# RWKV-7 triangular inverse: the level masks move from GpSimd to VectorE, and four loads are untied from a fifth

## The diff under test

In levels 1 to 5 the product p takes the whole triangle l_c as its left side. The mask is put on p instead: VectorE multiplies p, as it leaves PSUM, with the level's constant (transposed) and writes a_c, where ScalarE copied p before. GpSimd keeps one mask per chunk, that of level 0 ("pairs"). ScalarE has no work left in the inverse. On the sync engine's queue the load of v gets a signal and waits of its own; w, k, a and r of tile t+1 wait for the elementwise work of tile t, and no longer for the turning of v and the product with v. The load of g now comes ahead of those of the next tile.

```diff
--- before.py
+++ after.py
@@ -48,7 +48,7 @@
 
 
 LEVELS = 6
-CONSTS = [("ident", P), ("ones", P), ("head_ones", P), ("causal", P), ("wkv", P), ("ident2", C), ("levels", LEVELS * C)]
+CONSTS = [("ident", P), ("ones", P), ("head_ones", P), ("causal", P), ("wkv", P), ("ident2", C), ("pairs", C), ("levels", (LEVELS - 1) * C)]
 PAIR = (slice(0, HEAD), slice(HEAD, P))
 CONST_AT = {name: sum(n for _, n in CONSTS[:i]) for i, (name, _) in enumerate(CONSTS)}
 NCONST = sum(n for _, n in CONSTS)
@@ -1919,7 +1919,7 @@
 
         self.side = Slots(k, "side", [k.bank(b) for b in (2, 3)])
         self.main = Slots(k, "main", [k.bank(b) for b in range(4, 8)])
-        self.loaded, self.g_loaded = Sig(k, "wkv_in", 16), Sig(k, "wkv_g_in", 16)
+        self.loaded, self.v_loaded, self.g_loaded = Sig(k, "wkv_in", 16), Sig(k, "wkv_v_in", 16), Sig(k, "wkv_g_in", 16)
         self.ew, self.ea = Sig(k, "wkv_prepared_v"), Sig(k, "wkv_prepared_s")
         self.masked, self.inv_v, self.inv_p = Sig(k, "wkv_masked"), Sig(k, "wkv_inverse_v"), Sig(k, "wkv_level")
         self.chain_v, self.chain_s = Sig(k, "wkv_state"), Sig(k, "wkv_chain_s")
@@ -1951,11 +1951,17 @@
 
         def load(t):
             if t:
-                for of in (self.ew(("bk_k", t - 1)), self.side.done(("bonus", t - 1, 1)), self.ew(("dec", t - 1)), self.ew(("ar_r", t - 1)),
-                           k.mm(("v_turned", "wkv", t - 1, 1)), self.ea(("e2", t - 1))):
+                for of in (self.ew(("bk_k", t - 1)), self.ew(("rk0", t - 1)), self.ew(("dec", t - 1)), self.ew(("ar_r", t - 1)),
+                           self.ea(("e2", t - 1))):
                     sp.wait_ge(*of)
-            for name, dst in (("w", self.w_), ("k", self.k_), ("a", self.a_), ("r", self.r_), ("v", self.v_)):
+            for name, dst in (("w", self.w_), ("k", self.k_), ("a", self.a_), ("r", self.r_)):
                 sp.do.dma_start(dst, flat(name, t)).then_inc(*self.loaded.mark((name, t)))
+
+        def load_v(t):
+            if t:
+                sp.wait_ge(*self.side.done(("bonus", t - 1, 1)))
+                sp.wait_ge(*k.mm(("v_turned", "wkv", t - 1, 1)))
+            sp.do.dma_start(self.v_, flat("v", t)).then_inc(*self.v_loaded.mark(t))
 
         def load_g(t):
             if t:
@@ -1963,11 +1969,13 @@
             sp.do.dma_start(self.g_, flat("g", t)).then_inc(*self.g_loaded.mark(t))
 
         load(0)
+        load_v(0)
         for t in range(TT):
+            if t:
+                load_g(t - 1)
             if t + 1 < TT:
                 load(t + 1)
-            if t:
-                load_g(t - 1)
+                load_v(t + 1)
         load_g(TT - 1)
         yield
 
@@ -2014,7 +2022,7 @@
         ar4, bk4 = (v.rearrange("p (j w s) -> p j w s", w=2, s=C) for v in (self.ar[t % 2], self.bk))
         r_, k_, a_, w_, v_, kk_, ec_, en_, t_ = (self.r_, self.k_, self.a_, self.w_, self.v_, self.kk_, self.ec_, self.en_, self.t_)
         yield
-        ve.wait_ge(*self.loaded(("v", t)))
+        ve.wait_ge(*self.loaded(("r", t)))
         ve.do.tensor_tensor_scan(ec_, k.reset, w_, 0.0, ALU.mult, ALU.add).then_inc(*ew.mark(("sum", t)))
         ve.do.tensor_tensor(pairs(kk_), pairs(k_), spread_w("a_k_k_2"), ALU.mult).then_inc(*ew.mark(("kk0", t)))
         yield
@@ -2069,6 +2077,7 @@
         for spilled in self.proj.spilled:
             ve.wait_ge(*spilled("x"))
         y_here = self.y_t[:, :, t * P:(t + 1) * P]
+        ve.wait_ge(*self.v_loaded(t))
         for h in range(2):
             ve.wait_ge(*k.mm(("bonus", t, h)))
             ve.do.tensor_tensor(y_here[:, 4 * h:4 * h + 4, :], pairs(self.side.view(("bonus", t, h))),
@@ -2122,7 +2131,7 @@
                 yield
         for h in range(2):
             bank = main.take(("v_turned", t, h))
-            pe.wait_ge(*self.loaded(("v", t)))
+            pe.wait_ge(*self.v_loaded(t))
             pe.wait_ge(*main.free(("v_turned", t, h)))
             for i in range(4):
                 done = pe.do.transpose(bank[:, i * P:(i + 1) * P], self.v_[:, (4 * h + i) * P:(4 * h + i + 1) * P], k.ident)
@@ -2153,7 +2162,7 @@
         for c in range(2):
             n = self.chunk(t, c)
             if t:
-                ac.wait_ge(*self.inv_p((LEVELS - 1, t - 1, c)))
+                ac.wait_ge(*k.mm(("p", LEVELS - 1, t - 1, c)))
             for h in range(2):
                 for s in range(2):
                     key = ("scores", t, c, h, s)
@@ -2180,6 +2189,7 @@
 
 
 
+
     def columns(self, v, i, odd):
 
         return v.rearrange("p j (n s b) -> p j n s b", s=2, b=1 << i)[:, :, :, odd, :]
@@ -2195,16 +2205,15 @@
 
     def inverse_pe(self, pe, t, pump):
         unit_blocks = repeat(self.k.cst("ident2", C), KT)
-        av, qv = ([tiles(x[c], C) for c in range(2)] for x in (self.a_c, self.q_c))
+        av, qv, lv = ([tiles(x[c], C) for c in range(2)] for x in (self.a_c, self.q_c, self.l_c))
         for c in range(2):
-            pe.wait_ge(*self.inv_p((0, t, c)))
+            pe.wait_ge(*self.inv_p((t, c)))
             self.product(pe, ("p", 0, t, c), qv[c], unit_blocks)
             pump()
         for i in range(1, LEVELS):
             for c in range(2):
-                pe.wait_ge(*self.inv_p((i, t, c)))
                 pe.wait_ge(*self.g_ready(i - 1, t, c))
-                self.product(pe, ("p", i, t, c), qv[c], self.fgv(c)[1])
+                self.product(pe, ("p", i, t, c), lv[c], self.fgv(c)[1])
             pump()
             for c in range(2):
                 f, g = self.fgv(c)
@@ -2224,7 +2233,7 @@
     def inverse_ve(self, ve, t, pump):
         k, v, unit_blocks = self.k, self.inv_v, repeat(self.k.cst("ident2", C), KT)
         for c in range(2):
-            ve.wait_ge(*self.inv_p((0, t, c)))
+            ve.wait_ge(*self.inv_p((t, c)))
             if t:
                 ve.wait_ge(*self.inverse_done(t - 1, c))
             ve.do.tensor_tensor(self.fgv(c)[0], tiles(self.q_c[c], C), unit_blocks, ALU.add).then_inc(*v.mark(("f", 0, t, c)))
@@ -2234,6 +2243,11 @@
             ve.do.tensor_tensor(self.fgv(c)[1], tiles(self.main.view(key), C), unit_blocks, ALU.add).then_inc(*self.main.mark(key))
             pump()
         for i in range(1, LEVELS):
+            for c in range(2):
+                key = ("p", i, t, c)
+                ve.wait_ge(*k.mm(key))
+                ve.do.tensor_tensor(tiles(self.a_c[c], C), tiles(self.main.view(key), C),
+                                    repeat(k.cst("levels", C, at=(i - 1) * C), KT), ALU.mult).then_inc(*self.main.mark(key))
             pump()
             for c in range(2):
                 f, g = self.fgv(c)
@@ -2258,38 +2272,17 @@
         return self.main.done(("z", LEVELS - 1, t, c))
 
     def inverse_ac(self, ac, t, pump):
-        k = self.k
-        for c in range(2):
+        for _ in range(2 + 3 * (LEVELS - 1)):
             pump()
-        for i in range(1, LEVELS):
-            for c in range(2):
-                ac.wait_ge(*k.mm(("p", i, t, c)))
-                ac.do.copy(tiles(self.a_c[c], C), tiles(self.main.view(("p", i, t, c)), C)).then_inc(
-                    *self.main.mark(("p", i, t, c)))
-            pump()
-            for c in range(2):
-                pump()
 
     def inverse_po(self, po, t, pump):
         k = self.k
-
-        def level(i, c):
-            po.do.tensor_tensor(tiles(self.q_c[c], C), tiles(self.l_c[c], C),
-                                repeat(k.cst("levels", C, at=i * C), KT), ALU.mult).then_inc(*self.inv_p.mark((i, t, c)))
-
         for c in range(2):
             po.wait_ge(*self.main.done(("scores", t, c, 1, 1)))
             if t:
-                po.wait_ge(*k.mm(("p", LEVELS - 1, t - 1, c)))
-            level(0, c)
-        for c in range(2):
-            po.wait_ge(*k.mm(("p", 0, t, c)))
-            po.wait_ge(*self.inv_v(("f", 0, t, c)))
-            level(1, c)
-        for i in range(1, LEVELS - 1):
-            for c in range(2):
-                po.wait_ge(*k.mm(("p", i, t, c)))
-                level(i + 1, c)
+                po.wait_ge(*k.mm(("p", 0, t - 1, c)))
+            po.do.tensor_tensor(tiles(self.q_c[c], C), tiles(self.l_c[c], C), repeat(k.cst("pairs", C), KT), ALU.mult).then_inc(
+                *self.inv_p.mark((t, c)))
 
 
 
@@ -3345,9 +3338,10 @@
     }
     levels = []
     s, t = i % C, np.arange(C)[None, :]
-    for level in range(LEVELS):
+    parts["pairs"] = (s // 2 == t // 2) & (s % 2 == 0) & (t % 2 == 1)
+    for level in range(1, LEVELS):
         b = 1 << level
-        levels.append((s // (2 * b) == t // (2 * b)) & (s // b % 2 == 0) & (t // b % 2 == 1))
+        levels.append((s // (2 * b) == t // (2 * b)) & (s // b % 2 == 1) & (t // b % 2 == 0))
     parts["levels"] = np.concatenate(levels, axis=1)
     const = np.concatenate([parts[name].astype(np.float32) for name, _ in CONSTS], axis=1)
     reset = np.ones((P, T), np.float32)
```

## The program it belongs to

```python
def _wkv7_scan(r, decay, k, v, a_in, b_in):
    # S_t = S_{t-1} diag(w_t) + (S_{t-1} a_t) b_t^T + v_t k_t^T ;  y_t = S_t r_t
    def step(S, inp):
        r_t, w_t, k_t, v_t, a_t, b_t = inp
        sa = jnp.einsum('bhij,bhj->bhi', S, a_t)
        S = (S * w_t[:, :, None, :] + sa[..., None] * b_t[:, :, None, :]
             + v_t[..., None] * k_t[:, :, None, :])
        return S, jnp.einsum('bhij,bhj->bhi', S, r_t)
    ...
# in _rwkv7_time_mix, with r, w, k, v, a projected from x:
kk = k * k_k
kk = kk / jnp.maximum(jnp.sqrt(jnp.sum(kk * kk, axis=-1, keepdims=True)), 1e-12)
k = k * (1.0 + (a - 1.0) * k_a)
y = _wkv7_scan(r, jnp.exp(-jnp.exp(w)), k, v, -kk, kk * a)
y = _layer_norm(y, lnx_g, lnx_b, GN_EPS)
y = y + jnp.sum(r * k * r_k, axis=-1, keepdims=True) * v
```

## Baseline

| | before |
|---|---|
| time, median of 3 (lowest to highest) | 4249.62 us (4243.39 to 4252.41) |
| profiled execution: time / span | 4247.5 us / 4245.7 us |
| TensorE matmul busy | 3640.4 us (86%) |
| VectorE busy | 1691.1 us (40%) |
| ScalarE busy | 1483.4 us (35%) |
| GpSimd busy | 1158.2 us (27%) |
| the stretch of the RWKV inverses and chains | 1214 to 1822 us, about 76 us a tile |
| in 1442 to 1518 us: TensorE, VectorE, ScalarE, GpSimd busy | 59.24, 51.08, 29.19, 18.32 us of 76 |

### One profiled run, no edit

How to read it: one execution, slowest core, us unless ns; L and a number is a source line. 1 busy time by engine, 2 the same in 40 slices (tenths; PEclk the granted TensorE clock), 3 DMA queues, 4 the chain that set the end, 5 groups by cost and what they waited for, 6 DMA issues and landing times.

```text
span 4245.7 us, 58934 instructions
## 1 busy us (share of the span) xinstructions
PE 3640.4 (86%) x25664; PEld 3019.2 (71%) x25664; DVE 1691.1 (40%) x2531; ACT 1483.4 (35%) x2412; POOL 1158.2 (27%) x647
## 2 busy tenths in 40 slices
PE   6994489999958788778899999899866798999997
PEld 5873478776747777766788888678566676888885
DVE  2015434553356676646211113520177653111125
ACT  4113434454424333433311212331377533122122
POOL 3210024343311221233322223332133333221222
PEclk9996589899978889989999999899788898999998
DMA  3110022434510100122211112222100221111112
GB/s 125 60 40 8 0 99 80 139 115 138 151 63 32 62 32 32 37 100 70 65 50 50 45 50 65 94 93 82 67 30 31 75 80 64 50 50 50 45 60 85
DMA packets 129297, 282.90 MB, mean 67 GB/s; under 512 B 10864, under 2 KB 60272, under 8 KB 128912
## 3 DMA queue, kind: packets, MB, share of 16 engines
q1 hardware_dynamic: 129040, 279.13, 19.8%
HBM read 232.43 MB, written 46.66 MB: 66 GB/s over the span
## 4 chain that ended last, share of the span: by engine, by line
PE 73%; DVE 15%; ACT 6%; issue 2%; DMA 2%; POOL 1%; SPq 0%; DVEq 0%; ACTq 0%
PE psum L480 56%; PE psum L2192 4%; DVE arena_float L3175 2%; DMA arena_float<-scratch_v 2%; PE psum L2112 1%; PE psum L2316 1%; PE psum L3050 1%; PE psum L3029 1%; DVE tmp L2716 1%; PE psum L1984 1%; ACT x_t L703 1%; PE psum L538 1%; PE psum L2006 1%; DVE rena_float L523 1%; DVE x_t L666 1%
## 5 line engine op out<-in xcount | busy, mean ns | idle before, releaser
L480 PE MATMUL psum<-arena_float32r,arena_float32r 128*128 128x512 f32 x11328 | 2632.6, 394 | 108.4 <-POOL arena_float32r L419 46.1
L480 PEld LDWEIGHTS psum<-arena_float32r,arena_float32r 128*128 128x128 f32 x11328 | 2149.7, 190 | 582.6 <-POOL arena_float32r L419 50.3
L419 POOL TENSOR_TENSOR arena_float32r<-rena_float,arena_float32r 128x1024 fp32r<-128x1024 f32 x340 | 824.6, 2429 | 1674.7 <-ACT arena_float32r L412 1674.5
L412 ACT CAST arena_float32r<-rena_float 128x1024 fp32r<-128x1024 f32 x340 | 354.9, 1047 | 587.9 <-DMA rena_float<-in_w_down 298.4
L2716 DVE TENSOR_TENSOR tmp<-tmp 128x512 f32<-128x512 f32 x128 | 103.7, 842 | 507.6 <-ACT tmp L2703 507.6
L2192 PE MATMUL psum<-rena_float,rena_float 64*64 64x64 f32 x7168 | 247.5, 230 | 59.9 <-DVE rena_float L2246 40.8
L2192 PEld LDWEIGHTS psum<-rena_float,rena_float 64*64 64x64 f32 x7168 | 237.8, 146 | 76.1 <-issue 53.8
L2277 POOL TENSOR_TENSOR rena_float<-rena_float,const 128x512 f32<-128x512 f32 x96 | 142.3, 1490 | 503.6 <-ACT rena_float L2161 236.0
L2703 ACT ACTIVATE tmp<-psum 128x512 f32<-128x512 f32 x128 | 71.4, 597 | 465.4 <-PE psum L480 465.4
L2764 DVE TENSOR_TENSOR x_t<-x_t,psum 128x1024 f32<-128x1024 f32 (+1 forms) x64 | 61.1, 954 | 380.1 <-PE psum L480 380.1
L1595 DVE SCALAR_TENSOR_TENSOR rena_float<-x_t,vec,rena_float 128x511 f32<-128x511 f32 (+1 forms) x96 | 98.1, 1037 | 92.8 <-ACT rena_float L1588 92.8
(11 more groups left out here) (309 smaller groups left out, 3584.8 us busy)
## 6 DMA issues: line engine op xcount, KB each, us to landing
rena_float<-in_w_up SPq DMA_DIRECT2D x80, 512.0 KB, 3.4
rena_float<-in_w_down SPq DMA_DIRECT2D x80, 512.0 KB, 3.4
rena_float<-in_w_in SPq DMA_DIRECT2D x32, 512.0 KB, 3.5
rena_float<-in_w_kv SPq DMA_DIRECT2D x24, 512.0 KB, 3.5
x_t<-in_x_t SPq DMA_DIRECT2D x32, 256.0 KB, 6.5
rena_float<-in_w_out SPq DMA_DIRECT2D x16, 512.0 KB, 3.5
rena_float<-in_w_ple_gate SPq DMA_DIRECT2D x16, 512.0 KB, 3.4
rena_float<-in_w_r SPq DMA_DIRECT2D x16, 512.0 KB, 4.2
```

The costliest lines, as they stand in the source:

```text
L412: ac.do.copy(self.split(i)[0], self.whole(i)).then_inc(*self.high.mark(i))
L419: po.do.tensor_tensor(low, self.whole(i), high, ALU.subtract).then_inc(*self.low.mark(i))
L480: done = pe.do.matmul(out[:, half(h if self.h is None else n % 2)], part[:, kk, cols], x[:, kk, half(h)], start=first, stop=kk == self.kt ...
```

## On the chip

Run time went down by 1.1%.

| | before | after |
|---|---|---|
| time, median (lowest to highest) | 4248.22 us (4243.39 to 4252.41) | 4199.40 us (4197.23 to 4204.81) |
| ratio, 95% interval | | 0.9887 (0.9874 to 0.9899) |
| profiled execution: time / span | 4247.5 / 4245.7 us | 4204.81 / 4203.0 us |
| TensorE, VectorE, ScalarE, GpSimd busy | 3640.4, 1691.1, 1483.4, 1158.2 us | 3640.1, 1713.4, 1436.3, 1038.2 us |

What follows compares the result with a forecast made beforehand. TensorE was taken to bound the RWKV stretch, standing still for the next tile's norms and VectorE's middle-level additions. Loads 29 us plus masks net 8 us made 37 us less, 4212 us, between 4190 and 4236.

Steps and rivals of the forecast that it cites:

- All 29 us of the wait for the loads come off: RWKV recurrence, VectorE's scan: its 29.2 us wait for the loads (4.2 us a tile) vanishes once they are untied.
- VectorE does nothing else in that wait: RWKV recurrence, scan's wait for loads: VectorE is otherwise idle there, so all 29 us should come off.
- GpSimd's masks hold VectorE up by 3.5 us a tile: Middle levels of the inverse: three or four VectorE delays beside GpSimd's masks, 3.5 us a tile, go.
- GpSimd's own delays of TensorE: RWKV recurrence: TensorE's delays by GpSimd go too; no separate size given, within the net gain of 1 us a tile.
- The masks cost VectorE 2.7 us a tile on the path: Middle levels: about four of a tile's ten new VectorE masks lie in that stretch, costing 2.7 us.
- The rival, that all 55 us of masks fall on the path: VectorE's order: every mask holds up the next product, 55 us against 29 saved, 4276 us; chance of slower 0.07.

## Review

### Why the prediction was right, and where its sum was not

The kernel became faster by 48.8 us, 4199.4 us, inside the predicted range of 4190 to 4236 us; 37 us had been forecast. The main cause is that TensorE waits less, with the same busy time (3640.4 us before, 3640.1 after). Of the 41.3 us that the trace shows between the first product of a tile's inverse and the chain, 31.7 lie ahead of the norms, TensorE's sums of the squares of the next tile's keys: it stands still there for 33.5 us instead of 65.1 in seven tiles. VectorE finishes the next tile's scan (the running sum of w) and the key product (k times k_k), on which these norms rest, sooner. Two things had to go for that: the wait for the loads, and GpSimd's masks, which block VectorE's operations on two SBUF inputs. With the loads untied alone the kernel took 4229.0 us, 19.9 less; with the masks moved alone 4238.9 us, 10.0 less; with both 48.8 less. The missing 18.9 us belong to neither part alone. The forecast added the two parts up as if each stood by itself, which left these 18.9 us out; it put the loads alone 9 us too high. That its sum came within 12 us is partly luck, since these two errors offset each other in part.

- "All 29 us of the wait for the loads come off" was wrong as a term by itself. The untied loads let the scan start earlier, into the time of GpSimd's masks of the first levels. With those masks in place the scan took 2964 ns instead of 2291 and the key product 2213 instead of 1200, and the loads gave 19.9 us. Only with GpSimd quiet did the stretch from a tile's first product to its norms fall by 31.7 us in seven tiles. The step that failed is the sentence that VectorE does nothing else in that wait, so that all of it comes off: it was true of VectorE's own order, but the place to which the scan moved was not looked at.
- "GpSimd's masks hold VectorE up by 3.5 us a tile", 24.5 us in seven tiles, was the right mechanism and too small. When the changed kernel was made to run GpSimd's 80 masks for nothing, it lost 36.1 us. The 32 of levels 1 and 2 alone cost 22.4 us, of which the trace places 13.2 us before the norms, at the scan and the key product. The forecast had counted only the middle levels. There, from the product that spreads the finished norms over the keys again (the norms' return) to the bonus (TensorE's product for the term with r_k), all 80 masks cost 16.7 us: 8.6 in which TensorE stood still, and 8.1 in which its own products were slower, at a lower granted clock. The forecast also had GpSimd's own delays of TensorE go: these 16.6 us went, but TensorE then waits 13.5 us for VectorE's addition in level 0.
- "The masks cost VectorE 2.7 us a tile on the path", 19 us, was near in size, but only half of it is a wait. With the masks taken off VectorE, and ScalarE copying the product times zero instead (so that the levels 1 to 5 add nothing), the time fell by 11.4 us. The trace shows 17.3 us less, 2.5 a tile, from the norms' return to the bonus: TensorE stands still for 8.1 us less, and its products take 9.1 us less at a higher granted clock.
- The rival, that all 55 us of masks fall on the path, is refuted by the same run: 11.4 us do. With GpSimd still masking and the loads untied, the move of the masks to VectorE would have lost: 4235.5 us against 4229.0 for the loads alone.
- The forecast had no term for TensorE's clock. From the bonus product to the chain the seven tiles take 70.8 us instead of 76.8, with no less work, at a higher granted clock. This is no net gain: the products of the inverse lose about as much (255.7 us busy instead of 247.5), as the last section shows. The cause of either was not tried.

### What to carry to other kernels

When a wait is taken away, look at what runs at the place to which the work moves: here a scan freed from a transfer ran into GpSimd's masks, and the two parts of the change gave 48.8 us together and 29.9 us one by one. An engine that nobody waits for can still cost time: compare the mean duration of an operation beside it with the lowest one (2135 against 1219 ns), and see whose end the long ones follow. The masks moved from GpSimd to VectorE take one input from PSUM, and were not slowed beside GpSimd's masks (674 to 693 ns each, with 80 masks of GpSimd run in the same stretch); five operations of VectorE with both inputs in SBUF were. And when a wait comes or goes, look at TensorE's busy time beside its idle time: here the granted clock moved with these waits, and was about half of the 17.3 us that the stretch from the norms' return to the bonus gained when the masks were taken off VectorE, and of the 16.7 us that it lost when GpSimd masked for nothing.

### What the runs showed of the hardware

The four matrix products of a tile's bonus took 3.78 us in one tile before and 1.98 us in the same tile after, with the same shapes. TensorE in the stretches before and in this bonus, whose end the stretches leave out by 0.08 us (length, busy us and count, granted clock, transfer share, GB/s), first the kernel before, then the one after:

```profile
1496.70:1508.10 11.40, 7.95 (x225) 0.88 0.01 1
1508.10:1511.80 3.70, 3.70 (x8) 0.50 0.02 4
```

```profile
1473.90:1485.20 11.30, 8.43 (x224) 0.85 0.21 69
1485.20:1487.10 1.90, 1.90 (x6) 1.00 0.92 354
```

The granted clock in the bonus was 0.50, the lower level of 1.2 GHz, before, and 1.00, 2.4 GHz, after. What TensorE did ahead of it differs little: 7.95 us busy of 11.4 at a clock of 0.88 before, 8.43 of 11.3 at 0.85 after. Over the stretch the mean of these products is 950 ns before and 618 ns after:

```profile
L2006 PE MATMUL psum<-arena_float,const 128*128 128x512 f32 x28 | 22.6, 950 | 0.3 <-DVE arena_float L2067 0.3
```

```profile
L2014 PE MATMUL psum<-arena_float,const 128*128 128x512 f32 x28 | 13.9, 618 | 0.0
```

The products of the inverse go the other way, 247.5 us busy before and 255.7 after for the same 7168:

```profile
L2192 PE MATMUL psum<-rena_float,rena_float 64*64 64x64 f32 x7168 | 247.5, 230 | 59.9 <-DVE rena_float L2246 40.8 <-POOL rena_float L2277 16.6 <-ACT rena_float L2267 2.3
```

```profile
L2202 PE MATMUL psum<-rena_float,rena_float 64*64 64x64 f32 x7168 | 255.7, 235 | 49.0 <-DVE rena_float L2260 23.3 <-DVE rena_float L2243 13.5 <-DVE rena_float L2249 9.7
```

With the masks moved alone, the piece from the bonus to the chain is 67.5 us, and with the loads alone 73.0. The granted clock of this piece is 1.00 in all seven tiles in each of the four kernels whose VectorE multiplies with the masks: the changed one, the one with the masks moved alone, and the two in which GpSimd makes 80 or 32 masks for nothing. In the kernel before it is 0.82 to 1.00 by tile, with the loads alone 0.81 to 1.00, and with ScalarE copying instead 0.85 to 1.00. So in these traces the higher clock goes with the masks on VectorE and not with the loads; by what it comes about was not tried and stays open.

A short operation can be blocked as well as a long one: the scaling of 16 sums on VectorE has a median of 498 ns before and 175 ns after (ns: lowest, median, highest). With GpSimd's 80 masks run for nothing in the changed kernel, its mean is 500 ns again.

```profile
L2414 DVE TENSOR_SCALAR stats<-stats x8: 174/498/508, 1302.6 to 1847.1; 128x16 f32<-128x16 f32 x8
```

```profile
L2407 DVE TENSOR_SCALAR stats<-stats x8: 175/175/175, 1296.9 to 1804.4; 128x16 f32<-128x16 f32 x8
```
